# Gate products moved up, pointwise groups side by side, the last tile split, the gate's row in the first slab's home, and two w_out pieces late, in a hybrid decoder layer on eight cores

## What was changed

- **Slab order.** Each M slab stands elsewhere, M7 right behind G7 instead of between C0 and C1. Q0 moves from the fourth place behind V0 and M2; G2, A1, M0, Q1, M1, G3 and V0 move up by one place.
- **Chains.** Channel group 2 is convolved in two halves instead of one piece of 1024 tokens, and the order of the last chains is (7,0), (5,2), (6,0), (7,1), (6,1) instead of (6,0), (7,0), (5,2), (7,1), (6,1).
- **Planner.** FO gets a bonus of 0.8 us in the order of VectorE.
- **Homes.** `gate_bc` lies where slab 0 was, and the two w_out pieces that lay there, 0 and 1, lie in `hT`. So the broadcast waits only for slab 0's last unit, and the two pieces are loaded with pieces 13 to 15 when all units are done. SyncE waits for the last part of w_out ahead of the residual tiles instead.
- **Pointwise.** PW 0 to 3 run side by side: for each z tile as it comes, one product into each of four banks.
- **Last tile.** FO of tile 7 makes its first pass into another buffer as soon as the mean is there, and takes the reciprocal behind it; its two stores are issued by SyncE. Each half of a tile has its own semaphore, so no store waits for another half's landing.

```diff
--- before.py
+++ after.py
@@ -37,13 +37,14 @@
 C_BADA, C_CW, C_CB, C_LG, C_LB, C_BPW, C_FLAG, C_SK, C_BG = 0, 32, 280, 288, 296, 304, 312, 314, 318
 NCP = 334
 
-SLABS = [("G", 0), ("G", 1), ("K", 0), ("Q", 0), ("G", 2), ("A", 1), ("M", 0), ("Q", 1), ("M", 1), ("G", 3),
-         ("V", 0), ("G", 4), ("A", 0), ("M", 2), ("Q", 2), ("G", 5), ("M", 3), ("Q", 3), ("M", 4), ("G", 6),
-         ("A", 2), ("M", 5), ("G", 7), ("A", 3), ("M", 6), ("C", 3), ("C", 2), ("C", 0), ("M", 7), ("C", 1)]
+SLABS = [("G", 0), ("G", 1), ("K", 0), ("G", 2), ("A", 1), ("M", 0), ("Q", 1), ("M", 1), ("G", 3), ("V", 0),
+         ("M", 2), ("Q", 0), ("G", 4), ("A", 0), ("M", 3), ("Q", 2), ("G", 5), ("M", 4), ("Q", 3), ("M", 5),
+         ("G", 6), ("M", 6), ("A", 2), ("G", 7), ("M", 7), ("A", 3), ("C", 3), ("C", 2), ("C", 0), ("C", 1)]
 WSLABS = [s_ for s_ in SLABS if s_[0] != "M"]
 ITERS = [(g, b) for g in range(4) for b in range(8)]
 SUMS = [(c, tg) for c in range(6) for tg in range(2)] + [(6, 0), (7, 0), (6, 1), (7, 1)]
-CHAINS = [(0, 0), (1, 0), (0, 1), (1, 1), (3, 2), (2, 2), (4, 0), (4, 1), (6, 0), (7, 0), (5, 2), (7, 1), (6, 1)]
+CHAINS = [(0, 0), (1, 0), (0, 1), (1, 1), (3, 2), (2, 0), (4, 0), (2, 1), (4, 1), (7, 0), (5, 2), (6, 0), (7, 1),
+          (6, 1)]
 LIVE = 3
 FIRST = [("Ga", 0, 0), ("Gb", 0, 0)]
 SECOND = [("Gs", 0), ("Ga", 1, 0), ("Gb", 1, 0), ("Gs", 1), ("K", 0, 0, 0), ("K", 0, 1, 0), ("K", 0, 0, 2), ("K", 0, 1, 2)]
@@ -127,7 +128,7 @@
         if k == "wout":
             kc = row[1]
             if kc < 2:
-                return [("done", 0)]
+                return [("done", piece_after[kc])]
             if kc < 6:
                 return [("S", 15 if kc < 4 else 31)]
             return [("E2", 31)] if kc == 6 else [("done", piece_after[kc])]
@@ -240,7 +241,7 @@
     for si in range(len(SLABS) - NWB, len(SLABS)):
         slot = (NADA + si - NRES) % NWB
         piece_after[7 + 2 * slot] = piece_after[8 + 2 * slot] = si
-    piece_after.update({kc: len(SLABS) for kc in range(13, KC)})
+    piece_after.update({kc: len(SLABS) for kc in (13, 14, 15, 0, 1)})
     ahead = sorted(range(KC), key=lambda kc: (piece_after.get(kc, -1), kc))
     c0_rows = [("c0", 0, 0), ("c0", 1, 0), ("c0", 0, 1), ("c0", 1, 1)] + [("c0", r, 2) for r in range(2, 8)]
     glu_rows = [("glu", 0, 0), ("gsa", 0), ("gsb", 0), ("glu", 1, 0), ("gsa", 1), ("gsb", 1), ("glu", 0, 1), ("glu", 1, 1)]
@@ -273,7 +274,7 @@
                 start = max(at, clock[eng])
                 tab = table_of(row) if eng == "act" else None
                 key = start - bonus.get(row[0], 0.0) if eng == "pe" else start if eng == "dma" else start + (
-                    0.6 if row[0] == "conv" else -0.5 if row[0] in ("VA", "VB", "VR") else 0.0) + (0.7 if tab not in (None, state["table"]) else 0.0)
+                    0.6 if row[0] == "conv" else -0.5 if row[0] in ("VA", "VB", "VR") else -0.8 if row[0] == "FO" else 0.0) + (0.7 if tab not in (None, state["table"]) else 0.0)
                 rank = (key, n) if eng == "dma" else (key, at, n)
                 if pick is None or rank < pick[0]:
                     pick = (rank, start, row)
@@ -426,12 +427,12 @@
     mu_sb = sb("mu_sb", [128, 512], F32, o_P + 4096)
     rs_sb = sb("rs_sb", [128, 512], F32, o_P + 6144)
     tnorm = [sb("tnorm%d" % i, [128, 512], F32, o_P + 8192 + i * 2048) for i in range(2)]
-    wout_at = [o_g0, o_g0 + 4096] + [o_qT + i * 4096 for i in range(4)] + [o_P] + \
+    wout_at = [o_hT + 12288, o_hT + 16384] + [o_qT + i * 4096 for i in range(4)] + [o_P] + \
               [o_wb + i * 4096 for i in range(6)] + [o_hT + i * 4096 for i in range(3)]
     woutb = [sb("woutb%d" % i, [128, D], BF16, wout_at[i]) for i in range(KC)]
     lng_bc = sb("lng_bc", [128, D], F32, o_uT)
     lnb_bc = sb("lnb_bc", [128, D], F32, o_uT + 8192)
-    gate_bc = sb("gate_bc", [128, D], F32, o_hT + 12288)
+    gate_bc = sb("gate_bc", [128, D], F32, o_g0)
     tg_sb = [sb("tg_sb%d" % i, [128, 1024], F32, o_hT + 20480 + i * 4096) for i in range(2)]
     sq4 = sb("sq4", [128, D], BF16, o_hT + 28672)
 
@@ -469,7 +470,7 @@
     wo_base = [0, 2 * 512, 4 * 512]
     loads = order["dma"]
     late = [(NADA + si - NRES) % NWB for si in range(len(SLABS) - NWB, len(SLABS))]
-    by_part = [list(range(WF))] + [[WF + 2 * i, WF + 2 * i + 1] for i in late] + [list(range(WR, KC))]
+    by_part = [list(range(2, WF))] + [[WF + 2 * i, WF + 2 * i + 1] for i in late] + [list(range(WR, KC)) + [0, 1]]
     slot_last = {(NADA + si - NRES) % NWB: last_unit[si] for si in range(len(SLABS) - NWB, len(SLABS))}
 
     def bank(row):
@@ -480,6 +481,13 @@
 
     def wo_part(kc):
         return [i for i in range(5) if kc in by_part[i]][0]
+
+    def store_half(e, t8, hf, landed):
+        e.wait_ge(s_og, 5 * t8 + 4 + hf)
+        if t8 >= 4:
+            e.wait_ge(d_out[t8 % 4][hf], 16)
+        e.dma_start(out=out_d.ap()[t8 * 128:(t8 + 1) * 128, hf * 1024:(hf + 1) * 1024],
+                    in_=tile_at(t8, hf * 1024, 1024)).then_inc(landed, 16)
 
     def x_wait(e, n):
         e.wait_ge(d_x[n % NXS], 16 * (n // NXS + 1))
@@ -498,7 +506,8 @@
         d_lg, d_lb, d_wpw = (sem(n) for n in ("d_lg", "d_lb", "d_wpw"))
         d_wo = [sem("d_wo%d" % i) for i in range(5)]
         d_xt = [sem("d_xt%d" % i) for i in range(4)]
-        d_out = [sem("d_out%d" % i) for i in range(4)]
+        d_out = [[sem("d_out%d%d" % (i, hf)) for hf in range(2)] for i in range(4)]
+        d_end = [sem("d_end%d" % hf) for hf in range(2)]
         s_eb, s_ebv, s_mods, s_unit, s_S, s_TP, s_PV, s_ln, s_pw, s_wo = (
             sem(n) for n in ("s_eb", "s_ebv", "s_mods", "s_unit", "s_S", "s_TP", "s_PV", "s_ln", "s_pw", "s_wo"))
         s_va, s_vb2, s_vr, s_ts = (sem(n) for n in ("s_va", "s_vb2", "s_vr", "s_ts"))
@@ -527,10 +536,10 @@
             e.dma_start(out=bass.AP(gsc_d, 0, [[1, 128], [128, 16]]), in_=gateT[:, :],
                         allow_slow_non_contiguous=True).then_inc(d_gs, 16)
             e.wait_ge(d_gs, 16)
-            e.wait_ge(s_unit, n_unit)
-            e.wait_ge(d_wo[4], 16 * len(by_part[4]))
+            e.wait_ge(s_unit, last_unit[0] + 1)
             e.dma_start(out=gate_bc[:, :], in_=bass.AP(gsc_d, 0, [[0, 128], [1, D]])).then_inc(d_gb, 16)
             e.wait_ge(s_pw, 8)
+            e.wait_ge(d_wo[4], 16 * len(by_part[4]))
             for t8 in range(2):
                 e.dma_start(out=tile_at(t8, 0, D), in_=xs_d.ap()[t8 * 128:(t8 + 1) * 128, :]).then_inc(d_xt[t8], 16)
             e.wait_ge(s_conv, len(conv_no))
@@ -540,10 +549,15 @@
             for t8 in range(2, 8):
                 if t8 >= 4:
                     e.wait_ge(d_xt[t8 % 4], 16)
-                    e.wait_ge(d_out[t8 % 4], 32)
+                    e.wait_ge(d_out[t8 % 4][0], 16)
+                    e.wait_ge(d_out[t8 % 4][1], 16)
                 e.dma_start(out=tile_at(t8, 0, D), in_=xs_d.ap()[t8 * 128:(t8 + 1) * 128, :]).then_inc(d_xt[t8 % 4], 16)
-            for i in range(4):
-                e.wait_ge(d_out[i], 64)
+            for hf in range(2):
+                store_half(e, 7, hf, d_end[hf])
+            for hf in range(2):
+                for i in range(4):
+                    e.wait_ge(d_out[i][hf], 32 if i < 3 else 16)
+                e.wait_ge(d_end[hf], 16)
 
         @block.gpsimd
         def _(e):
@@ -579,7 +593,7 @@
 
             def wout_load(kc):
                 if kc < 2:
-                    e.wait_ge(s_unit, last_unit[0] + 1)
+                    e.wait_ge(s_unit, n_unit)
                 elif kc < 6:
                     e.wait_ge(s_S, 16 if kc < 4 else 32)
                 elif kc == 6:
@@ -623,13 +637,9 @@
                     wout_load(n)
                 else:
                     wpw_load(n)
-            for t8 in range(8):
+            for t8 in range(7):
                 for hf in range(2):
-                    e.wait_ge(s_og, 5 * t8 + 4 + hf)
-                    if t8 >= 4 or hf:
-                        e.wait_ge(d_out[t8 % 4], 32 * (t8 // 4) + 16 * hf)
-                    e.dma_start(out=out_d.ap()[t8 * 128:(t8 + 1) * 128, hf * 1024:(hf + 1) * 1024],
-                                in_=tile_at(t8, hf * 1024, 1024)).then_inc(d_out[t8 % 4], 16)
+                    store_half(e, t8, hf, d_out[t8 % 4][hf])
 
         @block.tensor
         def _(e):
@@ -810,6 +820,22 @@
                 elif kind == "PW":
                     n = row[1]
                     f, tg = n % 8, n // 8
+                    if n == 0:
+
+                        e.wait_ge(d_wpw, 32)
+                        for n4 in range(4):
+                            free_bank(ring["prev"][("PW", n4)])
+                        for kc in range(8):
+                            e.wait_ge(s_z, kc + 1)
+                            for n4 in range(4):
+                                bk = bank(("PW", n4))
+                                ins = e.matmul(psf[:, bk:bk + 512], lhsT=wpwb[:, kc, n4 * 128:(n4 + 1) * 128],
```

(28 more changed lines are left out.)

## The program it belongs to

```python
shift, scale, gate = jnp.split(silu(c) @ w_ada + b_ada, 3, axis=-1)
h = x * (1.0 + scale) + shift
q, k, v, g_attn, glu_a, glu_b, g_conv = jnp.split(h @ w_in, SPLIT_POINTS, axis=-1)
y_attn = banded_sink_attention(q, k, v, rel_bias, sinks) * silu(g_attn)   # window 128, 16 heads, 4 kv heads
u = causal_depthwise_conv(glu_a * sigmoid(glu_b), conv_w, width=31) + conv_b
y_conv = (silu(layer_norm(u, conv_ln_g, conv_ln_b)) @ w_pw + b_pw) * silu(g_conv)
out = layer_norm(ALPHA * x + gate * (concat([y_attn, y_conv]) @ w_out), ln_g, ln_b)
```

## The kernel as it stood

| | us |
|---|---|
| median of 3 runs | 715.32 |
| lowest and highest of them | 714.09, 731.19 |
| the profiled execution's own time | 714.27 |
| its span on the slowest core (core 0) | 712.7 |
| spans of the eight cores | 704.3 to 712.7 |
| mean granted TensorE clock of the cores | 0.955 to 0.960 |

### Its profile

One profiled execution on the slowest core, in us unless ns is written; L12 is line 12 of the kernel. 1 busy time (PEld: TensorE's weight loads), 2 busy tenths in 40 slices (PEclk: granted clock), 3 DMA queues, 4 the chain that ended last, 5 costly groups with the idle time before them and its releaser, 6 DMA issues.

```text
span 712.7 us, 11593 instructions; the slowest of 8 cores (704.3 to 712.7 us)
## 1 busy us (share of the span) xinstructions
PE 556.8 (78%) x3874; PEld 288.0 (40%) x3874; DVE 502.3 (70%) x754; ACT 283.3 (40%) x647; POOL 62.4 (9%) x104
## 2 busy tenths in 40 slices
PE   0111106399999999999999999999979958999970
PEld 0111103144444467455655555554434423444430
DVE  4000001179999999999998999999994477378862
ACT  1111101144211374428766968995561153012120
POOL 5101102010000000000000000010110000001110
PEclk9999998589999999999999999999999998999995
DMA  8999999959435951356097363279699771174321
GB/s 142 194 189 192 190 195 198 187 199 170 90 61 97 147 97 32 67 95 121 2 168 129 60 104 74 45 140 159 110 94 105 124 235 59 60 251 162 123 98 74
DMA packets 22425, 89.78 MB, mean 126 GB/s; under 512 B 4416, under 2 KB 5600, under 8 KB 15840
## 3 DMA queue, kind: packets, MB, share of 16 engines
q0 software_dynamic: 13968, 76.59, 57.3%
q1 hardware_dynamic: 8400, 12.46, 6.1%
HBM read 139.00 MB, written 8.79 MB: 207 GB/s over the span
## 4 chain that ended last, share of the span: by engine, by line
PE 58%; DMA 22%; issue 9%; DVE 7%; ACT 2%; POOL 1%; DVEq 0%; POOLq 0%; ACTq 0%
PE psf L652 36%; DMA wb<-wada 14%; PE psf L689 13%; DMA woutb<-wout 4%; DVE vT L1073 4%; DMA wres<-wslabs 3%; PE psf L705 2%; PE psf L757 2%; PE psf L778 2%; PE psf L791 1%; PE psf L766 1%; PE psf L663 1%; DVE vT L1120 1%; ACT zT L972 1%; DMA out<-vT 0%
## 5 line engine op out<-in xcount | busy, mean ns | idle before, releaser
L1073 DVE SCALAR_TENSOR_TENSOR vT<-uT,cpk,vT 128x512 f32<-128x512 f32 (+1 forms) x390 | 317.3, 867 | 5.3 <-ACT vT L910 1.0
L652 PE MATMUL psf<-hT,wb 128*128 128x512 bf16 (+1 forms) x1344 | 262.1, 350 | 0.3 <-DVE gateT L1059 0.3
L652 PEld LDWEIGHTS psf<-hT,wb 128*128 128x128 bf16 x1344 | 115.7, 97 | 129.3 <-issue 0.7
L652 PE MATMUL psf<-chl,wb 128*128 128x2 bf16 x768 | 23.4, 164 | 101.1 <-DMA wb<-wada 101.1
L1012 DVE COPY mtmp<-psf 128x2 f32<-128x2 f32 x16 | 2.6, 160 | 113.3 <-PE psf L652 113.3
L863 ACT ACTIVATE hT<-xst,modT,s1T 128x640 bf16<-128x640 f32 (+1 forms) x32 | 26.5, 865 | 113.1 <-DVE s1T L1017 83.7
L652 PEld LDWEIGHTS psf<-chl,wb 128*128 128x128 bf16 x768 | 22.4, 101 | 105.8 <-issue 104.3
L689 PE MATMUL psf<-woutb,yTa 128*128 128x512 bf16 x256 | 60.6, 379 | 1.7 <-DMA woutb<-wout 1.1
L689 PE MATMUL psf<-woutb,sgcT 128*128 128x512 bf16 x256 | 60.6, 379 | 0.0
L923 ACT ACTIVATE P<-psf,nm 128x161 f32<-128x161 f32 x128 | 48.8, 395 | 10.0 <-DVE nm L1081 9.4
L981 ACT ACTIVATE sq<-vT,nmean 128x2048 bf16<-128x2048 f32 x8 | 16.0, 2000 | 86.4 <-DVE nmean L1170 86.4
(11 more groups left out here) (101 smaller groups left out, 582.1 us busy)
## 6 DMA issues: line engine op xcount, KB each, us to landing
wb<-wada POOLq DMA_DIRECT2D x24, 1024.0 KB, 19.6
wb<-wslabs POOLq DMA_DIRECT2D x19, 1024.0 KB, 11.0
woutb<-wout POOLq DMA_DIRECT2D x16, 512.0 KB, 11.3
vT<-xs SPq DMA_DIRECT2D x8, 1024.0 KB, 10.2
out<-vT POOLq DMA_DIRECT2D x16, 512.0 KB, 3.1
xst<-xT POOLq DMA_DIRECT2D x8, 640.0 KB, 23.2
xst<-xT POOLq DMA_DIRECT2D x8, 512.0 KB, 30.5
wres<-wslabs POOLq DMA_DIRECT2D x2, 1024.0 KB, 27.3
```

The source lines that it names most:

```text
L652: ins = e.matmul(out, lhsT=l, rhs=r, start=(i == 0), stop=(i == len(pairs) - 1))
L1073: e.scalar_tensor_tensor(out=acc[:, lo:lo + n], in0=ub[:, 2 + j + lo:2 + j + lo + n], scalar=cpk[:, C_CW + r * 31 + j:C_CW + r * 31 + j + ...
```

## Expected

TensorE was taken to bound the projections and second output half, with 21.7 us lost between. 19.3 (PW 8) + 0.3 (bank) + 4.8 (tail) - 1.0 (C3) = 23.4 us off 714.27 us gave 691 us, range 685 to 706 us.

## Measured

Change in run time: -3.0%.

The changed kernel takes **692.48 us** (median of 9 runs, lowest 690.34) against 713.66 us (10 runs, lowest 711.75) for the kernel before beside it. The ratio is **0.9704, 95% interval 0.9686 to 0.9722**. The forecast was 691.0 us. The total is right, and two of its terms are not. The two medians are over all runs; the ratio, and every ratio and median further down, leave out the runs in which the cores of a die had a lower clock than the others.

A forecast was written before the change was run, and what follows sets the result against it.

The forecast's parts named there:

- What bounds the kernel: TensorE bounds projections and second output half; between them 17.8 us idle and 3.9 us slow starts make 21.7 us.
- The gate's products moved up: M7 behind G7: gate write issued near 442 us, 80 us early, hidden by projections; one 0.28 us bank wait goes.
- TensorE did not wait for C3: that term: Projections: slab C3, slowed by the early gate write, lands 1 us late for TensorE; bounds 0 and 4 us.
- The slabs reordered: Projections: first scores 31 us later, covered by 41 us; TensorE 0; VectorE's half taps +2.5 us, taken as 0.
- The rival of a wait in the projections: Projections: C3 4 us late or attention steps ahead of their time, 3 to 10 us, 694 to 701 us; chance 0.16.
- Side by side: First four pointwise groups: z ahead of TensorE, no slow start, output product starts at 545.5 instead of 550.43 us.
- Pieces: Output product: seven w_out pieces wait for C1's end, 529.24 us, and land at 553.5 us.
- The rival in which they are slow by themselves: Output product: w_out pieces slow without the gate write, seven take 44.6 us, total 715 us; chance 0.08.
- VectorE ahead of PW 8: Second half's first pointwise product: z ready at 573.8 us, PW 8 17.3 us earlier, 19.3 us without its slow start.
- The tail: Last tile split: second half's store at 698.6 instead of 703.77 us; 4.8 us taken, bounds 2.4 and 5.2 us.
- Sum: Whole kernel: 19.3 + 0.3 (bank) + 4.8 - 1.0 (C3) = 23.4 us, from 714.27 to 690.9 us.

The follow-up runs named there:

- the 64-byte rows alone: The kernel before with the gate's columns permuted so its write to DRAM is 128 rows of 64 bytes, nothing moved: 700.52 us, ratio 0.981.
- the one with 64-byte rows: The changed kernel with its gate row written as 128 rows of 64 bytes instead of 2048 single values: 692.09 us, ratio 0.968.
- The run in turn: The changed kernel with the first eight pointwise groups one after the other again: 695.44 us, ratio 0.975.
- the run in before's order: The kernel before, its own slabs, chains and homes, plus split last tile, pointwise groups side by side and 64-byte gate rows: 689.78 us, ratio 0.965.

## Afterwards

### Why the prediction was right, and where it was wrong

**What bounds the kernel: right.** The passage around the first half's end and the tail held the time, and TensorE's work stayed as it was.

**The gate's products moved up: right, with half of the path to it.** M7 back costs 16 us of the total, and the 64-byte rows alone gain 11 us behind WO 0. The prediction read the cause from the rate of DMA ahead of and behind the write's issue, and the rate held up: the output product became 13.3 us shorter, with 14.4 forecast. But it put the late gate row down to the write's landing, 39.0 us. Four cores of before have that landing after 10.0 to 11.3 us and a late gate row all the same, behind the pieces.

TensorE did not wait for C3: that term was 0, the lower bound, and not 1.0. The load itself was slowed. Landing of C3 (shortest) and C2 (longest) on core 7, in the changed kernel and in the one with 64-byte rows:

```profile
DMA to landing us min/median/max: 16.6/23.5/30.3
```
```profile
DMA to landing us min/median/max: 10.0/12.4/14.7
```

C3 landed at 459.3 us (458 forecast) and was needed at 462.16 us, not 459.07. C2 was issued 0.8 us behind C3 and not a slab later, and had 9 us to spare. The Trainium skill ("DMA: Bandwidth & Descriptors", Queues, rings and completion order) says that the rings take turns, by which C3 should wait near 4 us. The trace agrees that a slab issued ahead of the write is slowed, by 6.6 us here, but this cost TensorE nothing.

**The slabs reordered, taken as 0: wrong.** This is the step that failed. It argued that the first attention product isn't used before 312.3 us, so 41 us cover a shift of 31 us. That is so for attention. But what waits in this stretch is VectorE's time: Q0's scores feed its row minimum, and with them late it stands idle early and has its taps left over at the end. It lost 4.7 us to idling (16.6 instead of 11.9) and 2.5 us to half taps; less the 3 us of slack that is 4.2 us, near the 4.9 measured. The run in turn has the z tiles 4.9 us late, the run in before's order WO 0 5.2 us earlier; Q0 alone accounts for 3.7 and group 2 for 2.1 of them, each in one profiled execution; together that is over the 5.2, so the two overlap or one is too large. The bounds, up to +3 us and 0 for the order, did not hold it. The rival of a wait in the projections had the right place and another cause (C3, or attention steps); the slab that was late was G3, by 1.7 to 2.5 us on four cores.

**Side by side: the size was right, the result not.** It was worth 4.4 us up to WO 0 in the changed kernel, and 5.2 us in the order of before (385.0 against the 390.1 of the run with 64-byte rows). The assumption that z is ahead of TensorE failed, by the step above.

**Pieces: right.** 25.2 us from issue to landing, 24.3 forecast. The rival in which they are slow by themselves is out: with the cheap write, five are there by 549.6 us, 20 us behind their issue instead of 32.

**VectorE ahead of PW 8: right in effect.** z 15 came at 582.3 us, not 573.8, since all behind z of the first half was late. TensorE had WO 4 to do meanwhile and waited for nothing.

**The tail: mis-sized, 4.8 against 11.4 us.** The stores' own term was near: the last issue comes 5.7 us earlier, 5.2 forecast. The other 5.85 us lie between the last issue and the end (9.0 to 3.1 us), a term that the sum left out. Before's row had them in view, 703.77 us against the span's 712.7 with a landing of 3 us; they are GpSimd's DRAIN, 8.74 us behind its last issue. The first-byte times of the Trainium skill ("DMA: Bandwidth & Descriptors", Specifications) differ by 0.4 us between the two queues. The last store's landings agree, 3.1 us against 2.8; the rest of what the queue is worth lies in the DRAIN.

**Sum.** On the slowest core, -23.4 us were forecast and -21.6 measured: 3.4 and 4.0 us too hopeful up to WO 0, 1.1 in the output product, 6.6 too cautious in the tail. The total is near because two errors cancel.

### What to carry over

Where an engine has only a few us of slack in a stretch, moving work that feeds it isn't free because its result is used late: ask what that engine does in the meantime. Before a slow transfer is moved to where it is hidden, look at why it is slow: a permuted weight column made the same gain here with none of the reordering. A gain ahead of a transfer that doesn't move with it comes back only in part: here up to half of the cores waited for xs again, with no other work placed ahead of the wait. And the time behind the last store belongs to the tail: see which engine's queue closes last.

### What was not expected of the hardware

- 2048 values of 4 bytes to DRAM took 39.0 us on core 0 of before and 37.6 us on core 7 of the changed kernel. The same 8 KB as 128 rows of 64 bytes took 2.6 to 4.7 us at the first place and 9.4 to 13.6 us at the second. The loads beside it ran at 32 GB/s with the one and at 111 with the other.
- With 4-byte values one core of each pair (0 and 1, 2 and 3, and so on) has the write landed late and the other early: 35.0 to 39.0 against 10.0 to 11.3 us in before, 31.9 to 38.3 against 20.3 to 21.6 us in the changed kernel, 44.2 to 50.3 against 18.0 to 20.9 us with M7 back. Which of the two is late changes from run to run, and why was not tried.
- The program ends 9.0 us behind the last store's issue if that was on GpSimd's queue, and 3.1 us if on SyncE's, with landings of 3.1 and 2.8 us. GpSimd's closing DRAIN takes 8.6 to 8.7 us behind its last issue in every one of these kernels.
- Behind a wait of TensorE ahead of PW 8 the products start slowly. Behind 6.06 us of waiting 16 take 6.09 us instead of 3.62, with a mean granted clock of 0.79 at 575 to 591 us, where a core without the wait has 1.00. So that wait cost 2.5 us more than its own length in these 16 products alone.
- From the first pointwise product to the landing of the last w_out pieces, as xs's issue shows it, the cores of one program differ: 20.7 to 23.7 us in the changed kernel, 22.2 to 25.7 us with Q0 back. What decides it was not tried.
